# The context's columns laid out by the host, their norm multiplied on VectorE

### What does this kernel compute?

```python
def rms_norm_2(x, g):
    x32 = x.astype(jnp.float32)
    y = x32 * lax.rsqrt(jnp.mean(x32 * x32, axis=-1, keepdims=True) + EPS)
    return (y * g.astype(jnp.float32)).astype(x.dtype)
...
        h = modulate(rms_norm_2(x, norm_mix_g[i]), sh1, sc1)
...
            hc = modulate(rms_norm_2(ctx, norm_mix_g[i]), csh1, csc1)
...
    q, k, v = project(h)
    qc, kc, vc = project(hc)
```

### Which lines change?

The host also hands in the context transposed (ctx_columns, two parts of 1 MB). After the row squares are taken, each part is loaded over the rows in ctx_n, from ScalarE's queue. The reciprocal norms of the tokens are put on two diagonals by VectorE, and one matmul of a matrix of ones with them spreads the norms over all partitions of PSUM bank 1. VectorE multiplies the columns by them in place, in eight instructions; ScalarE modulates out of SBUF instead of PSUM. ScalarE's row scaling and TensorE's transposes are gone. The new semaphores are ctx_columns_landed, ctx_spread, ctx_normed and ctx_hf; the k chunk waits for all eight of ctx_normed, since it writes bank 1.

```diff
--- before.py
+++ after.py
@@ -120,6 +120,11 @@
         bias_t = at("bias_t", [P, 2, SEQ], E + 24 * KB)
         diag = at("diag", [P, 4, P], E + 24 * KB)
         ctx_n = [at("ctx_n0", [P, D], E + 8 * KB), at("ctx_n1", [P, D], E - 4 * KB)]
+
+        def ctx_columns(k):
+
+            return ctx_n[1 - k // 8][:, k % 8 * SEQ:(k % 8 + 2) * SEQ].rearrange("p (k n) -> p k n", k=2)
+
         post1 = at("post1", [P, C], 160 * KB)
         post2 = at("post2", [P, C], E + 8 * KB)
         gate_row = at("gate_row", [P, C], E + 10 * KB)
@@ -248,7 +253,10 @@
         gate_ready = sem("gate_ready")
         gate_stored = sem("gate_stored")
         ctx_std = sem("ctx_std")
-        ctx_scaled = sem("ctx_scaled")
+        ctx_columns_landed = [sem(f"ctx_columns_landed{i}") for i in range(NT)]
+        ctx_spread = sem("ctx_spread")
+        ctx_normed = sem("ctx_normed")
+        ctx_hf = sem("ctx_hf")
         head_ss = sem("head_ss")
         head_std = sem("head_std")
         dev_ready = sem("dev_ready")
@@ -285,7 +293,7 @@
         M, m = {}, 0
         for name, n in (("start", 8), ("a_g1", 1), ("att1a", 4), ("a_sh2", 1),
                         ("ln", 1), ("att1", 4), ("a_sc2", 1), ("x2", 5), 
-                        ("b_sh1", 1), ("b_sc1", 1), ("lat", 5), ("ctx", 4),
+                        ("b_sh1", 1), ("b_sc1", 1), ("lat", 5),
                         ("qkv2", 14), ("b_sh2", 1), ("qkv2b", 10), ("att2", 4), ("b_sc2", 1), ("x7", 5),
                         ("end", 0)):
             M[name] = m
@@ -837,13 +845,13 @@
             def ctx_modulated(e):
 
                 for b in range(2):
-                    act.wait_ge(tr_done[b], M["ctx"] + e + 1)
+                    act.wait_ge(ctx_normed, 2 * e + b + 1)
                     act.wait_ge(hlo_ready, 28 + 2 * e + b - 1)
                     for k in range(2):
                         kk = 4 * e + 2 * b + k
-                        s = act.activation(h_f[:, b, k * SEQ:(k + 1) * SEQ], ps[:, 6 + b, k * SEQ:(k + 1) * SEQ], ACT.Identity,
+                        s = act.activation(h_f[:, b, k * SEQ:(k + 1) * SEQ], ctx_columns(4 * e + 2 * b)[:, k, :], ACT.Identity,
                                            scale=cols[:, 6, kk:kk + 1], bias=cols[:, 7, kk:kk + 1])
-                    s.then_inc(tr_free[b], 1)
+                    s.then_inc(ctx_hf, 1)
 
             act.activation(stat[:, 60:61], zero[:, :], ACT.Silu)
             act.wait_ge(consts_landed, 16)
@@ -1282,10 +1290,10 @@
                     row_squares(2, ctx_n[1][:, :], 6, (ctx_landed, 16 * NT))
                 if o == 6:
                     row_squares(3, ctx_n[0][:, :], 7)
-                if o in (9, 11):
-                    t = int(o == 9)
-                    act.wait_ge(ctx_std, 2 - t)
-                    act.activation(ctx_n[t][:, :], ctx_n[t][:, :], ACT.Copy, scale=stat[:, 43 - t:44 - t]).then_inc(ctx_scaled, 1)
+                if o in (5, 7):
+                    h = int(o == 7)
+                    act.wait_ge(ss_ready, 3 + h)
+                    act.dma_start(ctx_n[1 - h][:, :], ins["ctx_columns"][h]).then_inc(ctx_columns_landed[h], 16)
 
             def last_u():
                 columns_of_u(NCH - 1, 6)
@@ -1514,9 +1522,9 @@
                 r = rows_rstd(n)
                 dve.tensor_scalar(diag[:, slot, :], ident[:, :], r, None, ALU.mult).then_inc(xn_ready, 1)
 
-            def split(n, b, m_, at_, f, hi_, lo_):
-
-                dve.wait_ge(tr_free[b], m_)
+            def split(n, there, at_, f, hi_, lo_):
+
+                dve.wait_ge(*there)
                 dve.tensor_copy(hi_[at_], f).then_inc(hhi_ready, 1)
                 dve.wait_ge(hhi_ready, n + 1)
                 dve.tensor_tensor(lo_[at_], f, hi_[at_].bitcast(F32), ALU.subtract).then_inc(hlo_ready, 1)
@@ -1524,13 +1532,13 @@
             def split_rows(n0, m_, s_, order):
                 ts, k0, nk = order[s_]
                 w = len(ts) * P
-                split(n0 + s_, 1 - s_ % 2, m_ + s_ // 2 + 1, (slice(None), slice(k0, k0 + nk), slice(ts[0] * P, ts[0] * P + w)),
+                split(n0 + s_, (tr_free[1 - s_ % 2], m_ + s_ // 2 + 1), (slice(None), slice(k0, k0 + nk), slice(ts[0] * P, ts[0] * P + w)),
                       h_f[:, s_ % 2, 0:nk * w].rearrange("p (k n) -> p k n", k=nk), h_hi, h_lo)
 
             def split_ctx(e):
                 for b in range(2):
                     k = 4 * e + 2 * b
-                    split(28 + 2 * e + b, b, M["ctx"] + e + 1, (slice(None), slice(k, k + 2), slice(0, SEQ)),
+                    split(28 + 2 * e + b, (ctx_hf, 2 * e + b + 1), (slice(None), slice(k, k + 2), slice(0, SEQ)),
                           h_f[:, b, :].rearrange("p (k n) -> p k n", k=2), hc_hi, hc_lo)
 
             dve.memset(ps[:, 6:8, :], 0.0).then_inc(banks_clear, 1)
@@ -2089,17 +2097,40 @@
                     u = G1_MIDDLE.index(m)
                     unit(UNITS * 8 + 6 + u, (6 + u) // 2, u % 2, 1, acc1)
 
+            def make_ctx_diag(n, slot):
+
+                dve.wait_ge(std_ready, n + 1)
+                r = stat[:, 36 + n:37 + n]
+                link(dve.reciprocal(r, stat[:, 32 + n:33 + n]))
+                dve.tensor_scalar(diag[:, slot, :], ident[:, :], r, None, ALU.mult).then_inc(ctx_std, 1)
+
+            def ctx_norm(e):
+
+                if e == 0:
+                    dve.wait_ge(ctx_spread, 1)
+                if e % 2 == 0:
+                    dve.wait_ge(ctx_columns_landed[e // 2], 16)
+                for b in range(2):
+                    c = ctx_columns(4 * e + 2 * b)
+                    dve.tensor_tensor(c, c, ps[:, 1, 0:SEQ].unsqueeze(1).to_broadcast([P, 2, SEQ]), ALU.mult).then_inc(ctx_normed, 1)
+
             def d_ctx(m):
                 d_g1_middle(m)
                 if m in (FF1 // P + RING + 6, FF1 // P + RING + 8):
                     n = 6 + int(m == FF1 // P + RING + 8)
-                    dve.wait_ge(std_ready, n + 1)
-                    dve.reciprocal(stat[:, 36 + n:37 + n], stat[:, 32 + n:33 + n]).then_inc(ctx_std, 1)
+                    make_ctx_diag(n, 9 - n)
 
             down_phase(T_DOWN1, F_DOWN1, FF1 // P,
                        [(1, 7, d_sc1), (7, 8, d_sc1_fold), (8, 9, d_sc1_cols), (9, FF1 // P // RING, d_g1(2, 9))],
                        True, PH_DOWN1, d_ctx)
-            down_turn(8, PH_DOWN1, T_QKV2, down_bufs, 18, M["lat"], split_ctx)
+            def beside_lat(e):
+                if e == 0:
+                    ctx_norm(0)
+                ctx_norm(e + 1)
+                split_ctx(e)
+
+            down_turn(8, PH_DOWN1, T_QKV2, down_bufs, 18, M["lat"], beside_lat)
+            ctx_norm(3)
             for e in range(2, 4):
                 split_ctx(e)
             dve.wait_ge(row_summed, 2)
@@ -2927,17 +2958,12 @@
                        [(1, 7, None), (7, 8, first_scale), (8, (K - 1) // RING, None),
                         (-(-(K + 1) // RING), (2 * K - LAST) // RING, None)], LAST, last_u, later_rows)
 
-            def ctx_rows(e):
-
-                pe.wait_ge(ctx_scaled, NT)
-                for b in range(2):
-                    bank_free(b, M["ctx"] + e)
-                    for k in range(2):
-                        kk = 4 * e + 2 * b + k
-                        for t in range(NT):
-                            mm = pe.transpose(ps[:, 6 + b, (k * NT + t) * P:(k * NT + t + 1) * P],
-                                              ctx_n[t][:, kk * P:(kk + 1) * P], ident[:, :])
-                    mm.then_inc(tr_done[b], 1)
+            def ctx_rstd(j):
+
+                if j == 0:
+                    pe.wait_ge(ctx_std, NT)
+                    pe.matmul(ps[:, 1, 0:SEQ], ones[:, :], diag[:, 2:4, :].rearrange("p t n -> p (t n)"), start=True, stop=True)\
+                        .then_inc(ctx_spread, 1)
 
             def b_g1_sums():
 
@@ -2945,8 +2971,9 @@
                 pe.wait_ge(x_half, 2 * PH_DOWN1 + 2)
                 sum_row(acc1, 0)
 
-            down_turn(T_QKV2, (*lat, 2, USE2["qkv2"]), M["lat"], 4, 18, b_g1_sums, ctx_rows)
+            down_turn(T_QKV2, (*lat, 2, USE2["qkv2"]), M["lat"], 4, 18, b_g1_sums, ctx_rstd)
             pe.wait_ge(row_read, 2)
+            pe.wait_ge(ctx_normed, KD // 2)
 
             def qkv2(i, shift=0, following=True, second=None):
                 T = T_QKV2 + i * (3 * CT)
@@ -3012,7 +3039,7 @@
 
 
 _INS = ["x", "ada_w", "ada_first", "ada_b", "constants", "conv_columns", "ffn_conv_columns",
-        "mix_post_g", "w_in_tiles", "w_out", "ffn_post_g", "w_gate", "w_up", "w_down", "ctx_2",
+        "mix_post_g", "w_in_tiles", "w_out", "ffn_post_g", "w_gate", "w_up", "w_down", "ctx_2", "ctx_columns",
         "w_ada_2", "b_ada_2", "na_w_qkv_2", "na_q_g_2", "na_k_g_2", "na_rpb_2", "na_w_o_2",
         "ffn_w_up_2", "ffn_w_down_2"]
 
@@ -3041,6 +3068,7 @@
                 (np.arange(P) % 32 == 0).astype(np.float32)[:, None]], axis=1)),
             "conv_columns": np.ascontiguousarray(np.concatenate([columns("conv_b", "conv_ln_g", "conv_ln_b"), conv_w], axis=1)),
```

(1 more changed line is left out.)

### Where does the old version spend its time?

How to read it: one execution, slowest core, us unless ns; L and a number is a source line. 1 busy time by engine, 2 the same in 40 slices (tenths; PEclk the granted TensorE clock), 3 DMA queues, 4 the chain that set the end, 5 groups by cost and what they waited for, 6 DMA issues and landing times.

```text
span 2570.6 us, 37966 instructions
## 1 busy us (share of the span) xinstructions
PE 2513.3 (98%) x13314; PEld 2081.6 (81%) x13314; DVE 1821.9 (71%) x2259; ACT 1293.3 (50%) x1852; POOL 158.2 (6%) x282
## 2 busy tenths in 40 slices
PE   7999989899999999999999999999999999999999
PEld 5877877787888888887888888887888888888887
DVE  4459788777988878887655555555688866667565
ACT  3369654634444445466534343435565555655444
POOL 0021000321300000000000010000000000000000
PEclk9999999999999999999999999999999999999999
DMA  9989668599987878787555555554488866656654
GB/s 399 415 333 371 231 240 319 189 326 337 323 296 254 279 248 304 269 313 245 188 173 164 172 167 175 165 176 151 153 277 283 268 205 188 187 165 207 193 194 165
DMA packets 220496, 623.94 MB, mean 243 GB/s; under 512 B 21060, under 2 KB 26468, under 8 KB 209120
## 3 DMA queue, kind: packets, MB, share of 16 engines
q1 hardware_dynamic: 205664, 554.76, 63.1%
q0 software_dynamic: 13904, 64.87, 7.1%
q10 hardware_dynamic: 816, 2.83, 0.3%
HBM read 616.57 MB, written 5.80 MB: 242 GB/s over the span
## 4 chain that ended last, share of the span: by engine, by line
PE 78%; DMA 9%; DVE 8%; ACT 3%; issue 2%; SPq 0%; DVEq 0%; ACTq 0%
PE ps L2372 12%; PE ps L2312 11%; PE ps L2314 11%; PE ps L2313 11%; PE ps L2374 6%; PE ps L2753 6%; PE ps L2754 5%; PE ps L2755 5%; DVE w_lo L1437 2%; DMA raw<-in_w_down 2%; DMA ada<-in_ada_w 2%; PE ps L2347 2%; PE ps L2351 2%; PE ps L2349 2%; DMA slot<-in_ada_first 2%
## 5 line engine op out<-in xcount | busy, mean ns | idle before, releaser
L1437 DVE TENSOR_TENSOR w_lo<-raw,w_hi 128x1024 fp32r<-128x1024 f32 x762 | 928.6, 1225 | 513.7 <-ACT w_hi L795 511.6
L795 ACT ACTIVATE w_hi<-raw 128x1024 fp32r<-128x1024 f32 x762 | 804.5, 1058 | 909.5 <-PE ps L2314 374.9
L2372 PE MATMUL ps<-h_both,w_hi 128*128 128x512 f32 (+1 forms) x1392 | 485.3, 394 | 1.8 <-DVE h_both L1522 0.8
L2312 PE MATMUL ps<-w_hi,h_both 128*128 128x512 f32 x1152 | 461.6, 401 | 7.2 <-DVE h_both L1522 5.5
L2314 PE MATMUL ps<-w_hi,h_both 128*128 128x512 f32 x1152 | 449.7, 390 | 0.0
L2313 PE MATMUL ps<-w_lo,h_both 128*128 128x512 f32 x1152 | 448.9, 390 | 0.0
L2374 PE MATMUL ps<-h_both,w_lo 128*128 128x256 f32 (+1 forms) x1392 | 388.6, 279 | 0.0
L2372 PEld LDWEIGHTS ps<-h_both,w_hi 128*128 128x128 f32 x1392 | 261.0, 188 | 63.4 <-DVE h_both L1522 1.4
L1449 DVE SCALAR_TENSOR_TENSOR acc<-ada,cact,acc 128x1024 f32<-128x1024 f32 x224 | 289.9, 1294 | 5.1 <-DMA ada<-in_ada_w 2.5
L2753 PE MATMUL ps<-w_hi,f_hi 128*128 128x512 f32 x680 | 265.8, 391 | 1.6 <-DVE f_lo L1722 0.9
L2312 PEld LDWEIGHTS ps<-w_hi,h_both 128*128 128x128 f32 x1152 | 216.6, 188 | 60.7 <-issue 7.2
(11 more groups left out here) (276 smaller groups left out, 3035.0 us busy)
## 6 DMA issues: line engine op xcount, KB each, us to landing
ada<-in_w_ada SPq DMA_DIRECT2D x192, 512.0 KB, 4.3
raw<-in_ffn_w_up SPq DMA_DIRECT2D x160, 512.0 KB, 4.5
raw<-in_na_w_qkv SPq DMA_DIRECT2D x96, 512.0 KB, 4.7
raw<-in_w_gate SPq DMA_DIRECT2D x88, 512.0 KB, 5.1
raw<-in_w_up SPq DMA_DIRECT2D x88, 512.0 KB, 4.9
raw<-in_w_down SPq DMA_DIRECT2D x88, 512.0 KB, 5.5
raw<-in_ffn_w_down SPq DMA_DIRECT2D x86, 512.0 KB, 4.6
raw<-in_w_in_tiles SPq DMA_DIRECT2D x80, 512.0 KB, 7.3
```

What stands on the lines that cost most here:

```text
L795: act.activation(w_hi[:, s, :], raw[:, s, :], ACT.Copy).then_inc(hi_ready, 1)
L1437: dve.tensor_tensor(w_lo[:, s, :], raw[:, s, :], w_hi[:, s, :].bitcast(F32), ALU.subtract).then_inc(lo_ready, 1)
L2312: pe.matmul(o, hi_[:, k, a], wh, start=(k == 0), stop=False)
L2372: pe.matmul(ps[:, 4 * part + g, :].rearrange("p (a n) -> p a n", a=2)[:, :, n], w_hi[:, s, a], h_both[:, :, k, n], start=(k == 0 and ts[-1 ...
```

### How long did it take before?

| | before |
|---|---|
| median of 3 runs | 2571.49 us (2570.01 to 2572.11) |
| profiled execution, its own time | 2572.33 us |
| its span in the profile | 2570.6 us |
| granted TensorE clock, mean | 0.997 |
| TensorE matmul (PE) busy | 2513.3 us, 98% |
| TensorE weight load (PEld) busy | 2081.6 us, 81% |
| VectorE (DVE) busy | 1821.9 us, 71% |
| ScalarE (ACT) busy | 1293.3 us, 50% |
| GpSimd (POOL) busy | 158.2 us, 6% |
| DMA | 623.94 MB, mean 243 GB/s |

### What happened to the run time?

Run time stayed within half a per cent, up by 0.41%.

| | before | changed |
|---|---|---|
| median | 2570.76 us (2568.88 to 2572.11, 6 runs) | 2582.84 us (2577.89 to 2591.58, 6 runs) |
| ratio, 95% interval | | 1.0041 (1.0027 to 1.0056): slower by 7 to 14 us |
| profiled execution, its span | 2572.33 us, 2570.6 us | 2585.21 us, 2583.5 us |
| granted TensorE clock, mean | 0.997 | 0.993 |
| TensorE matmul busy | 2513.3 us, 98% | 2515.5 us, 97% |

A forecast was written before the change was run, and what follows sets the result against it. TensorE, busy 98% of the span, was taken to bound the kernel. The turn's +2.0 us, the late weight tiles' +2.5 us and -0.5 us for ScalarE's scalings summed to +4 us, 2575.5 us, range 2571 to 2580.

The forecast's parts named there:

- the turn's term: Turn from first block's down projection into second block's qkv: TensorE waits for all eight products, 2 us lost.
- the loads' term: Down projection: 2 MB more on busy DMA engines makes w_down tiles later, 2.5 us more lateness reaching TensorE.
- The step that TensorE is let go 2 us later: First qkv tile in the turn: VectorE's order takes 11.4 us, TensorE let go at about 1251.7 instead of 1249.80.
- The gain: Turn: transposes and the wait ahead of them go, some 4.4 us; a spread matmul comes, about 0.5 us.
- The 0.5 us for ScalarE's scalings: Down projection: ScalarE's two scalings of 2.00 us go, taking about 0.5 us off the added lateness.
- The way to the other side: DMA engines have room for 2 MB, VectorE's products end ahead of TensorE: 2567.5 us; held unlikely, chance of faster 0.05.

### Why was the prediction right in its direction and wrong in its size?

The forecast was 2575.5 us with a range of 2571 to 2580, 4 us slower, from three terms: TensorE let go 2.0 us later than before in the turn, 2.5 us of further lateness of the down projection's weight tiles, less 0.5 us for ScalarE's missing scalings. The kernel took 2582.84 us against 2570.76, ratio 1.0041 (1.0027 to 1.0056): 12.1 us by the medians, 7 to 14 by the interval. Two steps failed: the turn's term had nothing for the lower clock behind a stop, and the loads' term was about half of what they cost.

**Main cause: VectorE in the turn.** It got 4.8 us of products in a stretch of its order in which it had stood idle only 1.6 of 10.5 us before (1240.2 to 1250.7 us), and TensorE waits for it 6.5 us ahead of the k chunk. Taking the products and their wait away alone made the turn 8.5 us shorter and the kernel 2572.24 us, ratio 1.0006 (0.9996 to 1.0016) to before. Removing only the wait for the products (norms copied to SBUF first) left 2579.51 us: TensorE then stopped 5.5 us at the fourth k tile, whose w_lo came 5.2 us later than without the products. It is the 4.8 us put into VectorE's order ahead of those tiles, not where TensorE's wait stands. Part of that order is itself waiting (4.0 us ahead of that w_lo, for a load and for ScalarE), so another order might have hidden some of it; none was tried.

**The step that TensorE is let go 2 us later was right.** The prediction summed VectorE's durations from the kernel before, which gave 11.4 us from the last w_lo tile of the turn to the eighth product. The changed kernel took 11.4 us (1248.35 to 1259.74), and its first k tile started 2.2 us later than before against the last group of latent columns. The gain was right too, within half a us: 4.4 us for the transposes and the wait ahead of them, less 0.5 for the matmul that spreads the norms. Without the products and their wait, TensorE is 4.4 us ahead of before at the first k tile and 4.0 us at the k chunk's transposes.

**What failed there: no term for the clock behind a stop.** The forecast gave the turn a loss of 2.0 us. TensorE was let go 2.2 us later, but the turn lost 4.5 us. After the 6.49 us stop the granted clock was 0.53 and 0.62 in the next two windows of 4 us, and eleven matmuls took 0.43 us instead of 0.23. The Trainium skill, page "TensorE: Matmul & The Clock Gate", Part 1, says that TensorE's clock is gated by how busy it has lately been and has two levels, 1.2 and 2.4 GHz. The trace agrees: the granted clock read 1.00 before the stop, near half behind it, and 1.00 again. The sum treated a stop as worth its own length.

**The second cause: the 2 MB of loads, put at about half of what they cost.** The forecast was 2.5 us more of the lateness of weight tiles that was already there, a figure without a working, less 0.5 us; found were 3.9 and 4.4 us in two traces of the changed kernel. The tile issued 0.4 us behind the second load landed after 8.8 us instead of some 5.8, TensorE stopped 3.5 us, and thirteen matmuls ran at the lower clock, 2.6 us; a shorter old stop later gave some of it back. In the kernel before, loading the same rows a second time at these places cost 4.4 us by the medians (2576.07 against 2571.62; ratio 1.0015, 1.0004 to 1.0026, or 1 to 7 us) with a stop of 4.0 us. Without the loads the stop is gone and the kernel takes 2578.01 us, ratio 1.0025 (1.0013 to 1.0038). The slowest w_down tile between 1095 and 1140 us took 7.9 to 9.4 us to land in the five traces with the extra 2 MB, and 6.6 to 7.3 us in the three without. So the mechanism, weight tiles that come late, is shown; the size is less sure. The down projection was 2.9 to 5.0 us longer in the five traces with the loads, but 2.0 us longer and 1.6 us shorter in the two changed kernels without them, which do the same work there. The 0.5 us for ScalarE's scalings was not tested by itself.

**Both costs by the medians.** Four forms of the changed kernel differ only in these two things (medians against the kernel before):

| | without VectorE's products | with them |
|---|---|---|
| without the loads | 2.7 us faster than before | 6.4 us slower |
| with the loads | 0.6 us slower | 12.1 and 10.5 us slower |

The products cost 9.1 us without the loads and 9.8 to 11.5 with them; the loads cost 3.3 us without the products and 4.1 to 5.7 with them. The first kernel of the table is the changed one without either, the last the changed one itself, measured twice. Each difference is uncertain by some 4 us, an estimate from the intervals of the ratios. Both costs are there in either row and column, and together they make most of the loss.

**The way to the other side did not happen.** It needed DMA engines with room and products that end ahead of TensorE. Neither held. With both costs away the kernel was 2.7 us faster, ratio 0.9990 (0.9980 to 1.0000), not the 4 us saved in the turn.

**What stays open: 2 to 4 us.** Turn and down projection make 8.4 us in one trace of the changed kernel and 8.1 in the other; the medians say 12.1 and 10.5, with intervals from 7 to 16. The first trace also lost 4.2 us before anything was changed, the second 0.3. In two of the experiments' kernels (the one with the norms copied first, and the one without loads and products) some 2.5 us more went near 1840 to 1850 us at lower clock, in a stage that the change doesn't touch and the kernel before ran at full clock. The changed kernel's runs spread over 13.7 us, those of the kernel before over 3.2 in six runs and 8.3 in 24 later ones. Whether that rest is chance, or the new program falls to the lower clock more often at old stops, was not settled.

### What carries over to other kernels?

Before work moves from a busy engine to one with idle time on average, add up the receiving engine's whole order over that stretch, to the next items that the busy engine waits for: VectorE was 71% busy overall and had 1.6 us idle in 10.5 exactly there. A stop of a TensorE-bound kernel costs its length and often the lower clock behind it; in the changed kernel's first trace 6.5 us cost 2.2 us more and 3.5 us cost 2.6 us more. That price is not fixed: it was six to thirteen matmuls of 0.2 us each in the traces here. An extra load beside a weight stream that is just in time is priced by the latest tile that it delays, so it belongs in a stretch where the ring has slack.

### What did the runs show of the hardware?

- The lower clock comes after short stops too, and not each time: after 1.79 us in one trace it was granted, after 1.97 us at the same place in another it was not. After each of seven stops between 1100 and 1300 us (3.52, 4.00, 4.08, 5.47, twice 6.49 and 6.50 us, in five traces), the first matmul read 0.79 or 0.80 us instead of 0.50, the mark of the lower clock. In the kernel without products it came later: behind stops of 2.43 and 2.12 us the first matmul read 0.49 and 0.50 us, and the row of matmuls at 0.63 us began 0.8 to 1.4 us after work resumed.
- ScalarE's modulation of 128x256 took a median of 589 ns out of SBUF and 562 ns out of PSUM. Moving its source to SBUF won nothing.
- A product of 128x512 with one operand broadcast out of PSUM took 0.68 us on VectorE. With the broadcast operand in SBUF it took 0.69 us, and an instruction of the same kind and size with one operand in PSUM and nothing broadcast took 0.68 to 0.69 us.
- A load of the same size brings a stop or none by where it falls. In the kernel before, 2 MB of context rows were loaded from 968 us on, and TensorE was busy 17.00 of the 17 us from there at a DMA share of 0.94. In the down projection of the changed kernel the second columns load, issued at 1120.9 us, was followed by the stop of 3.5 us, and without the loads there is none.
